# The opening of a two-block transformer kernel: x in three transfers, chunks ahead of the squares, five panels on banks of their own

## The chip, the cores and the metric

The kernel runs on one core of a Trainium2 chip. The metric is device time in microseconds (us) of one execution, as the median of several runs. One more execution was taken by the hardware profiler; the times below the table come from that one. Engines: PE is TensorE's matrix multiplication and PEld its weight load, DVE is VectorE, ACT ScalarE, POOL GpSimd, SP SyncE, which here only issues transfers.

## The reference

Two blocks run one after the other on 512 rows of width 1024, in float32. The first block is a mixer of four kinds (short convolution, dilated attention, forgetting attention, pooling), a cross attention to a memory, and a feed-forward layer with a convolution. The second is a gated spatial mixer, a differential attention and two gated feed-forward layers. What the change touches is the first layer's input projection:

```python
def rms_norm(t, g):
    tf = t.astype(jnp.float32)
    y = tf * lax.rsqrt(jnp.mean(tf * tf, axis=-1, keepdims=True) + RMS_EPS)
    return (y * g.astype(jnp.float32)).astype(t.dtype)
...
        xn = rms_norm(h, g_mix[l])
        proj = xn @ w_in[l]
        pa, pb, pc, pd = jnp.split(proj, [3 * G, 6 * G, 9 * G + N_GROUP_HEADS], axis=-1)
        ya = short_conv_mixer(pa, w_sconv[l])
        yb = dilated_mixer(pb, cos, sin)
```

## The kernel before, in words

**Split products.** Every float32 product is made of three matmuls: each operand is kept as a high half (`w_hi`, `xg_hi`), rounded by ScalarE, and a low half (`w_lo`, `xg_lo`), the rest, made by VectorE; `product` (L413 to L415) multiplies high by high, high by low and low by high into one bank.

**Weights.** They come as a stream of units of 128 x 1024 (512 KB). SyncE loads unit u into `w_raw[u % 2]` (L378) when VectorE has split unit u - 2. `split(u)` on ScalarE (L920) makes `w_hi` and waits until TensorE has finished unit u - 2 (`used`); `split(u)` on VectorE (L1412) makes `w_lo` behind it and counts `w_ready`, for which TensorE waits. There are two slots of each, so a unit can be split only while TensorE works on the one ahead of it.

**The input projection.** x lies transposed, as eight chunks of 128 x 512. The norm's gain goes into the chunks (`xg_hi`, L936 on ScalarE, `xg_lo`, L1418 on VectorE); its reciprocal root comes at the end. A *panel* is one unit times the eight chunks, 24 matmuls into one PSUM bank. There are 17 panels, on banks 0 and 1 in turn, and then four units of values. `scaled` (L1433, VectorE) evacuates a panel: it multiplies the bank by `r_cols`, the reciprocal root, and counts `w_in["evacuated"]`. A panel waits for the evacuation of the panel two ahead of it.

**The opening.** SyncE issues five transfers: parameters, chunks 0 to 3 of x, unit 0, chunks 4 to 7, unit 1 (L359 to L363). ScalarE waits for the first half of x, issues the load of the constants `con`, and then makes for each chunk its `xg_hi` and its square (L943), with the split of unit 0 behind the first. `squares` has two buffers, so a square waits for POOL's add of the one two ahead (`summed`, L2071). TensorE waits for `con`, multiplies panel 0 chunk by chunk, sums the squares over the partitions by a matmul with ones (`square_sums`, L433 and L436, banks 2 and 3), and goes on with panel 1. ScalarE takes the root of the sums (L961), VectorE the reciprocal (L1425), which both panels' evacuations need; only behind the first evacuation does VectorE split unit 2, for panel 2.

**Beside the panels.** VectorE makes the rotation's angles in eleven steps (L1508 to L1518), which stand between its evacuations; POOL starts the short convolution (L2094 to L2101) when panels 0 to 3 are evacuated.

## Time and profile before

| | |
|---|---|
| median of 3 runs | 2020.64 us (2019.9 to 2020.92) |
| the profiled execution | 2024.0 us, of which the span from first to last instruction is 2021.5 us |
| busy, share of the span | PE 96%, PEld 78%, DVE 53%, ACT 41%, POOL 13% |
| mean granted TensorE clock | 0.965 |

The span is the part of the execution that the trace shows; what lies around it is 2.5 us. A timeline row gives start, duration, engine, line, operation, what is written and what is read, and in brackets the idle time of the engine ahead of it with what ended it. Matmuls are pipelined, so their durations overlap; the pitch from start to start is what one costs. A row that ends in x7 stands for seven instructions in a row, with the time from the start of the first to the end of the last.

### The profile page before, as it was taken

To read this page: it belongs to the slowest core of one execution; us is meant where nothing else is said; L and a number is where in the kernel's file an instruction comes from. 1 tells how busy PE (TensorE), PEld (TensorE's weight loads), DVE (VectorE), ACT (ScalarE), POOL (GpSimd) and SP (SyncE) were. 2 spreads that over 40 slices of the span, in tenths; PEclk is the share of its full clock that TensorE was granted. 3 is DMA by queue.
4 is the path that set the end of the run, shared out by engine and by line. 5 is a ranking of instruction groups with operands and counts; after the bars stand their busy time and mean duration, and the time that the engine had idled before them with its cause. 6 is when DMAs were issued, how large, how long until landed. Compare 5 with 4: busy or idle time off the path is not lost.

```text
span 2021.5 us, 25376 instructions
## 1 busy us (share of the span) xinstructions
PE 1931.2 (96%) x8818; PEld 1572.5 (78%) x8818; DVE 1069.5 (53%) x1531; ACT 819.9 (41%) x1216; POOL 259.3 (13%) x206
## 2 busy tenths in 40 slices
PE   6998899899999999999999999999998999999998
PEld 5866788678888878888788888887776578888886
DVE  6666647547777622746644443254776364444323
ACT  4226435435454521552444442144555244444212
POOL 3803202011000000400200000022542020000001
PEclk9998999899999999998999999999997799999998
DMA  4231222112222232221223222323110023223222
GB/s 159 94 104 42 74 84 90 46 63 94 93 93 93 97 111 93 93 92 56 94 93 99 95 97 95 103 93 100 57 52 32 22 84 104 93 93 102 95 93 83
DMA packets 59111, 174.41 MB, mean 86 GB/s; under 512 B 5416, under 2 KB 19880, under 8 KB 58800
## 3 DMA queue, kind: packets, MB, share of 16 engines
q1 hardware_dynamic: 57696, 169.50, 25.3%
q10 hardware_dynamic: 1024, 2.94, 0.4%
q0 software_dynamic: 336, 1.25, 0.2%
q8 instruction: 34, 0.56, 0.1%
q14 instruction: 21, 0.17, 0.0%
HBM read 171.57 MB, written 2.10 MB: 86 GB/s over the span
## 4 chain that ended last, share of the span: by engine, by line
PE 80%; DVE 8%; issue 5%; ACT 4%; POOL 1%; DVEq 0%; DMA 0%; ACTq 0%; POOLq 0%; SPq 0%
PE ps L413 25%; PE ps L414 25%; PE ps L415 25%; ACT w_hi L920 2%; DVE conv_a L1794 1%; DVE conv_g L1794 1%; PE ps L822 1%; DVE w_lo L1412 1%; DVE r_cols L1425 1%; PE ps L884 1%; PE ps L833 1%; POOL square_sum L2071 1%; DVE at_e L2003 1%; DVE up_g L1433 1%; PE ps L582 0%
## 5 line engine op out<-in xcount | busy, mean ns | idle before, releaser
L1412 DVE TENSOR_TENSOR w_lo<-w_raw,w_hi 128x1024 fp32r<-128x1024 f32 x302 | 379.2, 1256 | 511.6 <-ACT w_hi L920 511.3
L413 PE MATMUL ps<-xg_hi,w_hi 128*128 128x512 f32 (+1 forms) x1448 | 566.9, 392 | 27.2 <-DMA con<-in_consts 13.6
L414 PE MATMUL ps<-xg_lo,w_hi 128*128 128x512 f32 (+1 forms) x1448 | 559.5, 386 | 0.0
L415 PE MATMUL ps<-xg_hi,w_lo 128*128 128x512 f32 (+1 forms) x1448 | 559.3, 386 | 0.0
L920 ACT ACTIVATE w_hi<-w_raw 128x1024 fp32r<-128x1024 f32 x302 | 317.7, 1053 | 582.3 <-PE ps L415 576.2
L413 PEld LDWEIGHTS ps<-xg_hi,w_hi 128*128 128x128 f32 x1448 | 274.3, 189 | 95.2 <-DVE w_lo L1412 15.8
L415 PEld LDWEIGHTS ps<-xg_hi,w_lo 128*128 128x128 f32 x1448 | 274.1, 189 | 54.9
L414 PEld LDWEIGHTS ps<-xg_lo,w_hi 128*128 128x128 f32 x1448 | 274.4, 190 | 53.7 <-issue 1.0
L413 PE MATMUL ps<-hid_hi,w_hi 128*128 (+1 forms) x528 | 206.2, 390 | 3.8 <-DVE w_lo L1412 3.8
L414 PE MATMUL ps<-hid_lo,w_hi 128*128 (+1 forms) x528 | 206.1, 390 | 0.0
L415 PE MATMUL ps<-hid_hi,w_lo 128*128 (+1 forms) x528 | 206.1, 390 | 0.0
L2068 POOL COPY square_sum<-squares 128x512 f32<-128x512 f32 x7 | 4.3, 618 | 1045.4 <-ACT squares L943 1045.4
L413 PEld LDWEIGHTS ps<-hid_hi,w_hi 128*128 128x128 f32 x528 | 99.5, 189 | 25.4 <-issue 4.2
L415 PEld LDWEIGHTS ps<-hid_hi,w_lo 128*128 128x128 f32 x528 | 99.5, 189 | 20.7
L414 PEld LDWEIGHTS ps<-hid_lo,w_hi 128*128 128x128 f32 x528 | 99.4, 188 | 20.5
L2071 POOL TENSOR_TENSOR square_sum<-square_sum,squares 128x512 f32<-128x512 f32 x49 | 78.7, 1607 | 62.7 <-ACT squares L943 61.9
L413 PE MATMUL ps<-w_hi,xg_hi 128*128 128x512 f32 x192 | 78.7, 410 | 4.7 <-DVE xa_k L1433 1.9
L415 PE MATMUL ps<-w_hi,xg_lo 128*128 128x512 f32 x192 | 76.1, 396 | 0.0
L414 PE MATMUL ps<-w_lo,xg_hi 128*128 128x512 f32 x192 | 76.0, 396 | 0.0
L1433 DVE TENSOR_TENSOR conv_a<-ps,r_cols 128x512 f32<-128x512 f32 x44 | 30.4, 692 | 78.7 <-PE ps L415 78.7
L1418 DVE SCALAR_TENSOR_TENSOR xg_lo<-x,par,xg_hi 128x512 fp32r<-128x512 f32 x56 | 66.7, 1208 | 9.3 <-ACT xg_hi L936 9.3
L936 ACT ACTIVATE xg_hi<-x,par 128x512 fp32r<-128x512 f32 x56 | 40.4, 722 | 58.8 <-DVE x L1456 58.8
(319 smaller groups left out, 2637.3 us busy)
## 6 DMA issues: line engine op xcount, KB each, us to landing
w_raw<-in_weights SPq DMA_DIRECT2D x315, 512.0 KB, 3.3
x<-in_x_cols SPq DMA_DIRECT2D x2, 1024.0 KB, 6.9
out_cols<-result SPq DMA_DIRECT2D x8, 256.0 KB, 2.2
squares<-in_mem_cols ACTq DMA_DIRECT2D x1, 512.0 KB, 3.9
sp_w<-in_spatial ACTq DMA_DIRECT2D x1, 512.0 KB, 3.6
sp_b<-in_spatial_bias ACTq DMA_DIRECT2D x1, 512.0 KB, 4.5
dil<-in_dil_table POOLq DMA_DIRECT2D x1, 448.0 KB, 6.5
alibi<-in_alibi_table ACTq DMA_DIRECT2D x1, 448.0 KB
```

The lines of the kernel that those rows point to most:

```text
L413: nc.tensor.matmul(to, wh, xh, start=start, stop=False)
L414: nc.tensor.matmul(to, wh, xl, start=False, stop=False)
L415: return nc.tensor.matmul(to, wl, xh, start=False, stop=stop)
L822: mm = nc.tensor.matmul(ps[:, 2 * (n % 2) + h, 0:w], q_[rows, block_], k_[rows, 0:w], start=k == 0, stop=k == 2)
L833: mm = nc.tensor.transpose(ps[:, 4 + n % 2, j * P:(j + 1) * P], at3["e"][:, 2 * (n % DIFF_SLOTS), j * P:(j + 1) * P], ident)
L920: nc.scalar.activation(w_hi[:, u % 2, :], w_raw[:, u % 2, :], ACT.Copy).then_inc(w_hi_ready, 1)
L936: nc.scalar.activation(xg_hi[:, c, :], x[:, c, :], ACT.Copy, scale=column(gain, c)).then_inc(xg_hi_ready, 1)
L1412: nc.vector.tensor_tensor(w_lo[:, u % 2, :], w_raw[:, u % 2, :], w_hi[:, u % 2, :].bitcast(F32), ALU.subtract).then_inc(w_ready, 1)
L1418: nc.vector.scalar_tensor_tensor(out=xg_lo[:, c, :], in0=x[:, c, :], scalar=column(gain, c), in1=xg_hi[:, c, :].bitcast(F32), op0=ALU.mult ...
L1433: return nc.vector.tensor_tensor(to, ps[:, bank, 0:cols], r_cols[:] if r is None else r, ALU.mult).then_inc(signal, 1)
L1794: nc.vector.scalar_tensor_tensor(out=to[:], in0=src[:, k:S + k], scalar=column("w_ffconv", at(k * 2 * FC + s * FC, i, 1)), in1=to[:], op0= ...
L2071: nc.gpsimd.tensor_tensor(sums[:], sums[:], squares[:, c % 2, :], ALU.add).then_inc(summed, 1)
```

## The change

It has five parts.

1. x comes in three transfers: chunks 0 and 1, then unit 0, then chunks 2 and 3, then chunks 4 to 7.
2. ScalarE first runs a small copy of 16 columns that POOL has zeroed, with its table load ahead of it. Then it makes all eight `xg_hi`, with the split of unit 0 behind the first and the load of the constants behind the second, then splits unit 1, and only then makes the eight squares, with the splits of units 2 and 3 among them and that of unit 4 behind them.
3. VectorE splits units 1 to 3 right behind the chunks and unit 4 ahead of the reciprocal.
4. TensorE runs panels 0 to 4 on banks 0, 1, 4, 5 and 6, with no wait for an evacuation. It waits for the constants and sums the squares behind panel 2. Panel 5 waits until two panels are evacuated; the later ones go on banks 0 and 1 in turn as before. VectorE evacuates panels 0 to 4 in a row ahead of the first rotation steps; from panel 3 on the split of unit p + 2 stands behind the evacuation of panel p.
5. The two gated feed-forward layers share one set of semaphores, whose counts go on from the first layer to the second; the waits are the same ones.

The core of the diff:

```diff
@@ -359,4 +362,5 @@
             sp.dma_start(par[:], params).then_inc(loads["input"], 16)
-            sp.dma_start(x[:, 0:KC // 2, :], x_cols[:, 0:KC // 2, :]).then_inc(loads["input"], 16)
+            sp.dma_start(x[:, 0:2, :], x_cols[:, 0:2, :]).then_inc(loads["input"], 16)
             sp.dma_start(w_raw[:, 0, :], weights[0]).then_inc(w_loaded[0], 16)
+            sp.dma_start(x[:, 2:KC // 2, :], x_cols[:, 2:KC // 2, :]).then_inc(loads["second"], 16)
             sp.dma_start(x[:, KC // 2:, :], x_cols[:, KC // 2:, :]).then_inc(loads["rest"], 16)
...
@@ -349,2 +349,5 @@
+        OPENING_BANKS = (0, 1, 4, 5, 6)
+        OPENING = len(OPENING_BANKS)
+
         ROWS = {"mix": 0, "first": 1, "a": 2, "kv": 3}
...
@@ -504,12 +509,18 @@
             u0 = FIRST["w_in"]
-            pe.wait_ge(loads["con"], 16)
-            panel(u0, None, ps[:, 0, :], xg_hi, xg_lo, 0)
-            square_sums("mix", 2, 3)
-            panel(u0 + 1, None, ps[:, 1, :], xg_hi, xg_lo)
-            with pe.Fori(0, 7) as i:
+            for p in range(OPENING):
+                panel(u0 + p, None, ps[:, OPENING_BANKS[p], :], xg_hi, xg_lo, None if p else 0)
+                if p == 2:
+                    pe.wait_ge(loads["con"], 16)
+                    square_sums("mix", 2, 3)
+            pe.wait_ge(w_in["evacuated"], 2)
+            for p in range(OPENING, OPENING + 2):
+                panel(u0 + p, None, ps[:, p % 2, :], xg_hi, xg_lo)
+            with pe.Fori(0, 4) as i:
                 for s in range(2):
-                    pe.wait_ge(w_in["evacuated"], at(s + 1, i, 2))
-                    panel(u0 + 2 + s, i, ps[:, s, :], xg_hi, xg_lo)
-            pe.wait_ge(w_in["evacuated"], 15)
-            panel(u0 + 16, None, ps[:, 0, :], xg_hi, xg_lo)
+                    p = OPENING + 2 + s
+                    pe.wait_ge(w_in["evacuated"], at(p - 1, i, 2))
+                    panel(u0 + p, i, ps[:, p % 2, :], xg_hi, xg_lo)
+            for p in (15, 16):
+                pe.wait_ge(w_in["evacuated"], p - 1)
+                panel(u0 + p, None, ps[:, p % 2, :], xg_hi, xg_lo)
...
@@ -982,10 +985,27 @@
+            act.wait_ge(small["steps"], 1)
+            nc.scalar.activation(rope["win"][:, 0:16], rope["pad"][:, 0:16], ACT.Copy)
             act.wait_ge(loads["input"], 2 * 16)
-            act.dma_start(con[:], consts).then_inc(loads["con"], 16)
-            norm_input("mix", "g_mix")
-            split(1)
-            norm_rms("mix", 2, 3)
-
             u0 = FIRST["w_in"]
-            split(u0 + 2)
+            for c in range(KC):
+                if c == 2:
+                    act.wait_ge(loads["second"], 16)
+                if c == KC // 2:
+                    act.wait_ge(loads["rest"], 16)
+                nc.scalar.activation(xg_hi[:, c, :], x[:, c, :], ACT.Copy, scale=column("g_mix", c)).then_inc(xg_hi_ready, 1)
+                if c == 0:
+                    split(u0)
+                if c == 1:
+                    act.dma_start(con[:], consts).then_inc(loads["con"], 16)
+            split(u0 + 1)
+            for c in range(KC):
+                if c >= 2:
+                    act.wait_ge(summed, c - 1)
+                nc.scalar.activation(squares[:, c % 2, :], x[:, c, :], ACT.Square).then_inc(sq_ready, 1)
+                if c == 2:
+                    split(u0 + 2)
+                if c == 6:
+                    split(u0 + 3)
+            split(u0 + 4)
+            norm_rms("mix", 2, 3)
...
@@ -993,5 +1013,5 @@
             nc.scalar.activation(lam_exp[:], lam_dot[:], ACT.Exp).then_inc(lams["exps"], 1)
-            with act.Fori(0, 4) as i:
-                split(u0 + 3, i)
-                split(u0 + 4, i)
+            with act.Fori(0, 3) as i:
+                split(u0 + 5, i)
+                split(u0 + 6, i)
...
@@ -1474,3 +1496,4 @@
                 gained("mix", "g_mix", c)
-            split(1)
+            for u in range(1, 4):
+                split(u)
...
@@ -1483,2 +1506,3 @@
             nc.vector.tensor_scalar(subln[:], column("b_subln"), 1.0 - LAMBDA_INIT, None, ALU.mult).then_inc(lams["dots"], 1)
+            split(4)
             norm_r("mix", True)
...
@@ -1486,10 +1510,8 @@
             u0 = FIRST["w_in"]
-            dve.wait_ge(used, u0 + 1)
-            scaled(mix["proj"][:, 0, :], 0, w_in["evacuated"])
-            split(u0 + 2)
-            def input_panel(s, i):
-                dve.wait_ge(used, at(u0 + 2 + s, i, 2))
-                scaled(chunk(mix["proj"], at(1 + s, i, 2)), 1 - s, w_in["evacuated"])
-                split(u0 + 3 + s, i)
+            def input_panel(p):
+                dve.wait_ge(used, u0 + p + 1)
+                scaled(mix["proj"][:, p, :], OPENING_BANKS[p] if p < OPENING else p % 2, w_in["evacuated"])
+                if p >= 3:
+                    split(u0 + p + 2)
...
@@ -1506,3 +1528,4 @@
             ang, turns, red = rope["ang"][:], rope["turns"][:], rope["red"][:]
-            input_panel(0, None)
+            for p in range(OPENING):
+                input_panel(p)
             step(nc.vector.tensor_copy(ang, rope["pos"][:]), rot["steps"])
...
@@ -1512,3 +1535,3 @@
             step(nc.vector.scalar_tensor_tensor(out=red, in0=turns, scalar=-TURN_1, in1=ang, op0=ALU.mult, op1=ALU.add), rot["steps"])
-            input_panel(1, None)
+            input_panel(OPENING)
             for part in (TURN_2, TURN_3, TURN_4):
...
@@ -1518,5 +1541,4 @@
             step(nc.vector.tensor_scalar(ang, ang, -1.0, math.pi / 2, ALU.mult, ALU.add), rot["steps"])
-            with dve.Fori(1, 4) as i:
-                for s in range(2):
-                    input_panel(s, i)
+            for p in range(OPENING + 1, 9):
+                input_panel(p)
             dve.wait_ge(lams["exps"], 1)
...
@@ -2072,2 +2094,3 @@
+            nc.gpsimd.memset(rope["pad"][:, 0:16], 0.0).then_inc(small["steps"], 1)
             pool.wait_ge(loads["input"], 2 * 16)
...
@@ -886,6 +897,6 @@
-            st = ffn_stages["gu1"]
+            st = ffn_stages["gu"]
             hidden("gu1", "ffn1", st, 4)
-            into_residual("down1", FC, 6, ffn["hi"], ffn["lo"], st["hid"], lambda k: k + 1,
-                          {0: (r_ready, NORM["ffn1"] + 1), 6: (st["scaled"], 2 * FC - 1), 7: (st["scaled"], 2 * FC)})
+            into_residual("down1", FC, 6, ffn["hi"], ffn["lo"], st["hid"], lambda k: FC + k + 1,
+                          {0: (r_ready, NORM["ffn1"] + 1), 6: (st["scaled"], 4 * FC - 1), 7: (st["scaled"], 4 * FC)})
```

What moves on the engines is shown at three places. **ScalarE's opening**, before (the pair of `xg_hi` and `squares` goes on for all eight chunks) and in the changed kernel, where other line numbers hold; `win<-pad` is the small copy, `w_hi` a split:

```order
L984 DMA con<-in_consts 128x687
L936 ACT_TABLE_LOAD
L936 ACTIVATE xg_hi<-x,par 128x512
L943 ACTIVATE squares<-x 128x512
L920 ACTIVATE w_hi<-w_raw 128x1024
L936 ACTIVATE xg_hi<-x,par 128x512
```

```order
L987 ACT_TABLE_LOAD
L987 ACTIVATE win<-pad 128x16
L995 ACTIVATE xg_hi<-x,par 128x512
L931 ACTIVATE w_hi<-w_raw 128x1024
L995 ACTIVATE xg_hi<-x,par 128x512
L999 DMA con<-in_consts 128x687
L995 ACTIVATE xg_hi<-x,par 128x512 x6
L931 ACTIVATE w_hi<-w_raw 128x1024
L1004 ACTIVATE squares<-x 128x512 x3
L931 ACTIVATE w_hi<-w_raw 128x1024
L1004 ACTIVATE squares<-x 128x512 x4
```

The squares stand behind all chunks and the split of unit 1, and the load of the constants behind the second chunk.

**VectorE from the last chunks to the first evacuations**, before and now; `w_lo` is a split, the four ISA rows and the two behind them are small preparations, RECIPROCAL `r_cols` is the reciprocal root and `proj<-ps,r_cols` an evacuation:

```order
L1418 SCALAR_TENSOR_TENSOR xg_lo<-x,par,xg_hi 128x512 x7
L1412 TENSOR_TENSOR w_lo<-w_raw,w_hi 128x1024
L1480 ISA lam_in,lam_dot<-lam_in 128x64
L1480 ISA lam_dot 128x1
L1480 ISA lam_in,lam_dot<-lam_in 128x64
L1480 ISA lam_dot 128x1
L1481 TENSOR_TENSOR par<-par 128x8
L1483 TENSOR_SCALAR subln<-par 128x1
L1425 RECIPROCAL r_cols<-square_sum 128x512
L1428 RECIPROCAL r_rows<-rms_rows 128x4
L1433 TENSOR_TENSOR proj<-ps,r_cols 128x512
L1412 TENSOR_TENSOR w_lo<-w_raw,w_hi 128x1024
```

```order
L1432 TENSOR_TENSOR w_lo<-w_raw,w_hi 128x1024 x3
L1503 ISA lam_in,lam_dot<-lam_in 128x64
L1503 ISA lam_dot 128x1
L1503 ISA lam_in,lam_dot<-lam_in 128x64
L1503 ISA lam_dot 128x1
L1504 TENSOR_TENSOR par<-par 128x8
L1506 TENSOR_SCALAR subln<-par 128x1
L1432 TENSOR_TENSOR w_lo<-w_raw,w_hi 128x1024
L1445 RECIPROCAL r_cols<-square_sum 128x512
L1448 RECIPROCAL r_rows<-rms_rows 128x4
L1453 TENSOR_TENSOR proj<-ps,r_cols 128x512 x4
L1432 TENSOR_TENSOR w_lo<-w_raw,w_hi 128x1024
```

Three more splits have moved ahead of the reciprocal; behind it four evacuations follow each other before the next split.

**VectorE at the rotation's steps**, before and now; `ang`, `turns` and `red` are the steps:

```order
L1433 TENSOR_TENSOR proj<-ps,r_cols 128x512
L1412 TENSOR_TENSOR w_lo<-w_raw,w_hi 128x1024
L1508 CAST ang<-pos 128x512
L1509 TENSOR_SCALAR ang<-ang,par 128x512
L1510 TENSOR_SCALAR turns<-ang 128x512
L1511 TENSOR_SCALAR turns<-turns 128x512
L1512 SCALAR_TENSOR_TENSOR red<-turns,ang 128x512
L1433 TENSOR_TENSOR proj<-ps,r_cols 128x512
L1412 TENSOR_TENSOR w_lo<-w_raw,w_hi 128x1024
L1515 SCALAR_TENSOR_TENSOR red<-turns,red 128x512 x3
L1516 TENSOR_SCALAR red<-red 128x512
```

```order
L1453 TENSOR_TENSOR proj<-ps,r_cols 128x512
L1432 TENSOR_TENSOR w_lo<-w_raw,w_hi 128x1024
L1531 CAST ang<-pos 128x512
L1532 TENSOR_SCALAR ang<-ang,par 128x512
L1533 TENSOR_SCALAR turns<-ang 128x512
L1534 TENSOR_SCALAR turns<-turns 128x512
L1535 SCALAR_TENSOR_TENSOR red<-turns,ang 128x512
L1453 TENSOR_TENSOR proj<-ps,r_cols 128x512
L1432 TENSOR_TENSOR w_lo<-w_raw,w_hi 128x1024
L1538 SCALAR_TENSOR_TENSOR red<-turns,red 128x512 x3
L1539 TENSOR_SCALAR red<-red 128x512
L1540 SCALAR_TENSOR_TENSOR ang<-red 128x512
```

The first five steps stood behind the evacuation of panel 1 and stand behind that of panel 4; the next six stood behind panel 2's and stand behind panel 5's.

## Rows read from the trace of the kernel before

**Rows 1.** Windows: us, busy us per engine (instructions), granted clock, DMA share, GB/s.

```profile
17.64:23.87 6.23, 4.53 (x16) 2.48 (x15) 6.23 (x4) 3.50 (x6) 5.80 (x5) 1.00 0.00 0
23.87:25.64 1.77, 1.77 (x10) 1.29 (x11) 1.46 (x7) 0.00 (x0) 0.00 (x0) 1.00 0.00 0
33.15:50.00 16.85, 16.85 (x74) 13.97 (x75) 11.39 (x18) 2.31 (x3) 3.72 (x2) 1.00 0.39 125
```

**Rows 2.** Timeline of TensorE (start us, us, engine, line, op), 13 to 34 us.

```profile
13.63 0.79 PE L413 MATMUL ps<-xg_hi,w_hi 128*128 128x512 f32 x1 [13.63 <-DMA con<-in_consts]
...
17.21 0.63 PE L415 MATMUL ps<-xg_hi,w_lo 128*128 128x512 f32 x1
17.64 0.48 PE L413 MATMUL ps<-xg_hi,w_hi 128*128 128x512 f32 x1
...
33.15 0.50 PE L413 MATMUL ps<-xg_hi,w_hi 128*128 128x512 f32 x1 [1.79 <-DVE w_lo L1412]
```

**Rows 3.** Timeline of ScalarE, two splits of weights while the panels run.

```profile
38.93 1.06 ACT L920 ACTIVATE w_hi<-w_raw 128x1024 fp32r<-128x1024 f32 x1 [6.48 <-PE ps L415]
44.37 1.06 ACT L920 ACTIVATE w_hi<-w_raw 128x1024 fp32r<-128x1024 f32 x1 [4.38 <-PE ps L415]
```

**Rows 4.** Timeline of VectorE in the opening.

```profile
9.27 0.75 DVE L1418 SCALAR_TENSOR_TENSOR xg_lo<-x,par,xg_hi 128x512 fp32r<-128x512 f32 x1 [9.27 <-ACT xg_hi L936]
10.65 1.23 DVE L1412 TENSOR_TENSOR w_lo<-w_raw,w_hi 128x1024 fp32r<-128x1024 f32 x1 [0.62 <-ACT w_hi L920]
11.79 10.89 DVE L1418 SCALAR_TENSOR_TENSOR xg_lo<-x,par,xg_hi 128x512 fp32r<-128x512 f32 x7
...
31.27 0.69 DVE L1433 TENSOR_TENSOR proj<-ps,r_cols 128x512 f32<-128x512 f32 x1
```

**Rows 5.** Timeline of POOL: adds of squares, first and last of the convolution.

```profile
11.83 11.99 POOL L2071 TENSOR_TENSOR square_sum<-square_sum,squares 128x512 f32<-128x512 f32 x7 [1.34 <-ACT squares L943]
...
46.14 2.15 POOL L2094 TENSOR_TENSOR pad<-proj 128x512 f32<-128x512 f32 x1 [22.27 <-DVE proj L1433]
...
56.41 2.31 POOL L2101 TENSOR_TENSOR proj<-proj,win 128x512 f32<-128x512 f32 x1
```

**Rows 6.** Timeline of SyncE: the second and the last of five transfers.

```profile
1.17 0.42 SPq L360 DMA_DIRECT2D x<-in_x_cols  x1
...
2.58 0.71 SPq L363 DMA_DIRECT2D w_raw<-in_weights  x1
```

**Rows 7.** DMA issues 1.17 to 2.58 us in order: KB each, us to landing.

```profile
x<-in_x_cols SPq DMA_DIRECT2D x1, 1024.0 KB, 5.5
w_raw<-in_weights SPq DMA_DIRECT2D x1, 512.0 KB, 6.3
x<-in_x_cols SPq DMA_DIRECT2D x1, 1024.0 KB, 8.3
w_raw<-in_weights SPq DMA_DIRECT2D x1, 512.0 KB, 10.8
```

**Rows 8.** Timeline of ScalarE in the opening, from the load of the constants on.

```profile
6.70 0.39 ACTq L984 DMA_DIRECT2D con<-in_consts  x1
...
8.43 0.72 ACT L936 ACTIVATE xg_hi<-x,par 128x512 fp32r<-128x512 f32 x1
9.05 0.61 ACT L943 ACTIVATE squares<-x 128x512 f32<-128x512 f32 x1
9.57 1.04 ACT L920 ACTIVATE w_hi<-w_raw 128x1024 fp32r<-128x1024 f32 x1
```

**Rows 9.** DMA queue of SyncE, 9.5 to 10.5 us: packets, MB, share.

```profile
q1 hardware_dynamic: 91, 0.35, 85.7%
```

**Rows 10.** Timeline of VectorE: the first and the last of six rotation steps.

```profile
41.16 2.14 DVE L1515 SCALAR_TENSOR_TENSOR red<-turns,red 128x512 f32<-128x512 f32 x3
...
44.53 0.43 DVE L1518 TENSOR_SCALAR ang<-ang 128x512 f32<-128x512 f32 x1
```

**Rows 11.** Windows, a stretch of the first attention.

```profile
144.10:168.00 23.90, 16.59 (x50) 9.66 (x51) 13.67 (x38) 14.66 (x38) 7.11 (x12) 0.50 0.20 65
```

More of the change, by code:

```diff
@@ L298, in column @@
             return par[rows, bass.ds(AT[name] + c, 1)]
-        loads = stage("loaded", "input", "rest", "con", "early", "tables", "mem", "spatial", "alibi")
+        loads = stage("loaded", "input", "second", "rest", "con", "early", "tables", "mem", "spatial", "alibi")
         N_EARLY, N_TABLES = 2, 3
@@ L333, in bass_two_blocks @@
         ffn_stages = {"up": stage("up", "scaled", "tapped", "steps", "gated", "product", "hid_hi", "hid", "zero"),
-                      "gu0": stage("gu0", "scaled", "gated", "product", "hid_hi", "hid"),
-                      "gu1": stage("gu1", "scaled", "gated", "product", "hid_hi", "hid")}
+                      "gu": stage("gu", "scaled", "gated", "product", "hid_hi", "hid")}
+        GATED = {"gu0": 0, "gu1": FC}
         a_in = stage("a_in", "scaled", "u", "v", "steps", "v_sq", "std", "normed", "v_hi", "v_lo",
@@ L925, in norm_input @@
                 for c in range(KC):
-                    if n == 0:
-                        if c == 1:
-                            split(0)
-                        if c == 0:
-                            act.wait_ge(loads["input"], 2 * 16)
-                        if c == KC // 2:
-                            act.wait_ge(loads["rest"], 16)
-                    else:
-                        act.wait_ge(x_ready, KC * (n - 1) + c + 1)
+                    act.wait_ge(x_ready, KC * (n - 1) + c + 1)
                     if not finals_only:
@@ L1471, in _ @@
                     split(0)
+                if c == 2:
+                    dve.wait_ge(loads["second"], 16)
                 if c == KC // 2:
@@ L1922, in swiglu @@
             def swiglu(name, norm, base):
[L1923 removed]
+                st, done = ffn_stages["gu"], GATED[name]
                 norm_r(norm)
@@ L2079, in _ @@
             sum_squares("mix")
-            counted = [0]
+            counted = [1]
             def step(ins):
@@ L2086, in step @@
                 pool.wait_ge(small["steps"], counted[0])
-            step(nc.gpsimd.memset(rope["pad"][:, 0:16], 0.0))
+            pool.wait_ge(small["steps"], 1)
             u = rope["pad"]
```

20 lines of the change are left out of this document (10 added, 10 removed).

## The prediction

> **What bounds the kernel now.** I read the busy shares first: TensorE is busy for 96% of the span, so the time moves only if TensorE starts earlier, waits less or does less. Then the busy time by stretches: from 33.15 us it works without a break (16.85 of 16.85 us), while in 17.64 to 23.87 us it works 4.53 of 6.23 us, and the 1.77 us after that are the square sums [rows 1]. So the waits to look at lie ahead of 33.15 us. TensorE's own timeline says what ends them: the first matmul starts at 13.63 us, when the constants land, and the third panel at 33.15 us, after the low half of its weights [rows 2]. Matmuls start 0.43 us apart up to 17.64 us (17.21 to 17.64). After that a panel takes 5.44 us, read from two splits that each follow a finished panel (38.93 and 44.37 us) [rows 3]; that is 0.227 us for each of its 24 matmuls. The two pitches are those of the lower and the upper level of the clock, 1.2 and 2.4 GHz.
>
> Why panel 0 ran from 13.63 to 23.7 us: on VectorE the first `xg_lo` takes 0.75 us, the next seven take 10.89 us together, 1.56 each [rows 4]. Beside them POOL adds squares, seven adds in 11.99 us, 1.71 each [rows 5]. ScalarE makes a chunk, its square, the next chunk, and a square waits for an add, so all three engines step at POOL's pace. Then the sum, the square root and the reciprocal stand ahead of the first evacuation at 31.27 us [rows 4], and the split of unit 2 stands behind that.
>
> **The change, part by part.** The sum is a schedule of the new opening up to the start of panel 5, against the same point before: 33.15 + 3 x 5.44 = 49.5 us.
>
> *Loads.* SyncE issued x's first half at 1.17 us and the last of the five transfers at 2.58; from issue to landing the two halves of x took 5.5 and 8.3 us, unit 0 6.3 and unit 1 10.8 [rows 6, 7]. With issues 0.47 us apart they land at 6.7, 10.4, 7.9 and 13.4 us. They land by the bytes ahead of them in one queue. Now unit 0 has only the parameters and half of the first half ahead, so it ends the same bytes that x's first half ended: I take 6.7 us for it. Bounds: 7.9 us (nothing gained) and 5.5 us (as if only its own 512 KB counted, by the 5.5 us of a 1 MB transfer). Chunks 2 and 3 take its old place, 7.9 us; the second half and unit 1 stay at 10.4 and 13.4. One more transfer costs SyncE 0.47 us, in time in which it waits anyway. Chunks 0 and 1 land well ahead of unit 0, about 4.7 us; the first table load goes into the wait for them and costs nothing.
>
> *ScalarE and VectorE to the first matmul.* A chunk takes 0.62 us of ScalarE (8.43 to 9.05), a split 1.04 us [rows 8]. Split of unit 0: 6.8 to 7.8 us. VectorE's half takes 1.23 us [rows 4]: 7.95 to 9.2. TensorE no longer waits for the constants here, so it starts at **9.2 us** (8.0 to 10.4 by the bounds). The constants are now asked for near 8.4 us and needed at 27 us: nothing.
>
> *Panel 0.* ScalarE makes chunks 1 to 3 from 7.8 us on and 4 to 7 from 10.4 to 13.1; without POOL's adds VectorE follows each at 0.75 us and ends at 13.9. TensorE wants chunk 7 only near 15.9, so it runs without a gap: 4.0 us at the lower level as before (13.63 to 17.64), then 15 matmuls at 0.227, 7.4 us in all, to 16.6 us. The length of the slow start is not sure: were it gone, 1.9 us less; were all 24 matmuls at 0.43, 3.0 us more. I take what the trace shows.
>
> *Panels 1 and 2.* Unit 1 is split on ScalarE from 13.4 to 14.5 us and on VectorE to 15.8: ahead of 16.6, no wait. Unit 2 is split when panel 0 has ended, with nearly 5 us in hand. Panel 2 ends at 16.6 + 10.9 = 27.5 us.
>
> *Squares.* They begin at 14.4 us. POOL's adds can start at 15.8; at the old 1.71 us each they end at 27.8, 0.3 us late. Only two splits of VectorE fall beside them in place of seven chunks, so I take less than that pace and no wait, and keep 0.5 us for the range. Sums on TensorE: 1.77 us, to 29.3.
>
> *Panels 3 and 4* run on banks of their own to 29.3 + 10.9 = 40.1 us. Their units are split at about 24 and 30 us. The root and the reciprocal come behind unit 4's split; from the end of the sums to the first evacuation took 31.27 - 25.64 = 5.6 us, so it is now at 34.9 us, and panel 5, which needs two evacuations, finds them at 36.3. The wait that TensorE had there is under panels 3 and 4; if the reciprocal came 4 us later it would show.
>
> **Sum:** panel 5 starts at 9.2 + 7.4 + 10.9 + 1.77 + 10.9 = 40.1 us instead of 49.5, **9.3 us less**. What follows goes by finished panels, so I let it move as a whole. The shared counters of the two gated layers are the same waits with other numbers: nothing. The profiled execution took 2024.0 us, so its like would take 2014.7; the median of the runs is 3.4 us lower, and 2020.64 - 9.3 = **2011.3 us**.
>
> **The rivals.** *The other queues cut in.* POOL's five loads wait for the first part of x, so they are now asked for some 2 us earlier (4.7 us, not 6.7). Against it: between 9.5 and 10.5 us SyncE's queue still had 85.7% of the DMA engines' time [rows 9], though ScalarE had asked for the constants at 6.70 us [rows 8] and POOL for its loads right after. If it were half and half from 8.8 us, x's second half would land at 12.0 and unit 1 near 15.0; its split would end 0.8 us behind panel 0 and the squares 0.9 us behind panel 2: 7.6 us gained, **2013.0**. The Trainium skill speaks for this rival: "DMA: Bandwidth & Descriptors", "Queues, rings and completion order", has each DMA engine take turns between queues with work, packet by packet; by it the sum would be 2013.0, and the 85.7% only partly bears it out.
>
> *Rope steps beside POOL.* Panel 3's evacuation releases POOL's convolution, seven instructions from 46.14 to 58.72 us [rows 5]. Six rope steps took 41.16 to 44.96 us [rows 10], before it. Now the convolution starts at 37 us and ends near 49.6, and these steps come behind panel 5, from 48 us; then evacuation 6 and the split for panel 8 at 53.8 us, which TensorE wants at 40.1 + 3 x 5.44 = 56.4. That is 2.6 us in hand. If POOL held on and steps and splits doubled, as `xg_lo` did (0.75 to 1.56), the split would come at 60 us: 3.6 us lost, **2014.9**. The Trainium skill's "SBUF — State Buffer", "SBUF: two separate sides", says that VectorE with two SBUF inputs and GpSimd shut each other out for a whole instruction; by that rule a step waits for one POOL instruction at most, and it agrees with the 1.56 us beside 1.71.
>
> *Given back.* If the next long wait behind the panels hung on something that comes at a fixed time, the gain would end there: **2020.6**. Against it: no load but the weights is still under way by then, and these follow the splits.
>
> *Slower: the clock stays low.* From 144.1 to 168.0 us TensorE was busy 16.59 of 23.90 us at a granted clock of 0.50 [rows 11], so an early, thinly fed start could stay at the lower level. Each matmul costs 0.20 us more there, so 46 more of them eat 9.3 us: the change loses if the clock is still low near the middle of panel 2, about 33 us. If it stays low for all five opening panels, 111 matmuls cost 22.5 us, and the time is 2020.64 + 13 = **2034**. Against it: the clock rose 4.0 us after the first matmul before, and stayed up through the gaps that followed.
>
> *Earlier still:* unit 0 lands at 5.5 us: 1.2 us more, **2010**.
>
> **How the numbers follow.** Forecast 0.57, the other queues 0.17, rope steps 0.08, earlier 0.06, given back 0.07, slow clock 0.05. The range of 2009 to 2015 takes in the first four and the bounds of start, clock and sums, which hardly all fall one way. A measurement here tells 0.2%, 4 us, from no change: faster 0.88, same 0.07, slower 0.05.
>
> **What the profile would show.** Right: first matmul near 9.2 us; `xg_lo` at 0.75 us or less, none waited for by TensorE; no wait ahead of panels 1 to 4; the reciprocal under panels 3 and 4; panel 5 near 40 us. Wrong: a wait of TensorE for `xg_lo` or unit 1's `w_lo` (queues), for `square_sum` (POOL), for `w_lo` ahead of panel 8 (rope), matmul starts 0.43 us apart beyond some 14 us (clock), or a kernel end that moves less than panel 5 does.

## The result, and the profile after

| | before | after |
|---|---|---|
| median, run side by side | 2021.16 us (10 runs) | 2016.32 us (10 runs) |
| ratio, 95% interval | | 0.997, 0.996 to 0.9979 |
| profiled execution, its span | 2024.0, 2021.5 us | 2016.18, 2014.0 us |
| start of panel 5 in it | 49.6 us | 43.9 us |

The ratio is worth 6.1 us of 2021 (4.2 to 8.1); one disturbed execution of 6963 us stands outside it. The forecast was 9.3 us and 2011.3; the time lies above the range's upper end of 2015.0. So the direction and the schedule hold, and the size does not: the forecast put no wait for the sums of the squares, and there is one. Panel 5 starts 5.7 us earlier instead of 9.3, and the gain, read at instructions that both programs share, stays at 5.7 us up to 150 us. Behind that the two profiled executions come nearer and draw apart again, between 2.8 and 7.2 us at ScalarE's table loads: in the attention stages the granted clock differs from place to place (0.83 before at 400 to 420 us, 0.69 after in the stretch of 20 us that stands for it), and the times of one kernel spread by about as much (2013.84 to 2017.55 us after). So the opening is compared by its rows, not by the time of one execution.

ScalarE's timeline of the kernel after, in the opening:

```profile
5.96 0.72 ACT L995 ACTIVATE xg_hi<-x,par 128x512 fp32r<-128x512 f32 x1 [3.71 <-DMA x<-in_x_cols]
7.24 1.06 ACT L931 ACTIVATE w_hi<-w_raw 128x1024 fp32r<-128x1024 f32 x1 [0.56 <-DMA w_raw<-in_weights]
...
11.37 2.56 ACT L995 ACTIVATE xg_hi<-x,par 128x512 fp32r<-128x512 f32 x4 [1.24 <-DMA x<-in_x_cols]
15.02 1.06 ACT L931 ACTIVATE w_hi<-w_raw 128x1024 fp32r<-128x1024 f32 x1 [1.09 <-DMA w_raw<-in_weights]
15.98 1.14 ACT L1004 ACTIVATE squares<-x 128x512 f32<-128x512 f32 x2
...
44.10 1.06 ACT L931 ACTIVATE w_hi<-w_raw 128x1024 fp32r<-128x1024 f32 x1 [4.38 <-PE ps L419]
```

Each bracket names what was late. The first chunks land at 5.96 us (forecast 4.7), unit 0 at 7.24 (6.7), the second half at 11.4 (10.4), and unit 1 at 15.0 (13.4): ScalarE stands idle for it for 1.09 us, and the squares stand behind that split. The last row is the split of unit 6, which follows panel 4; before, the same split stood at 49.81 us.

TensorE's timeline of the kernel after:

```profile
9.61 0.80 PE L417 MATMUL ps<-xg_hi,w_hi 128*128 128x512 f32 x1 [9.61 <-DVE w_lo L1432]
...
14.47 0.41 PE L419 MATMUL ps<-xg_hi,w_lo 128*128 128x512 f32 x1
...
17.48 0.41 PE L417 MATMUL ps<-xg_hi,w_hi 128*128 128x512 f32 x1
...
28.18 0.39 PE L419 MATMUL ps<-xg_hi,w_lo 128*128 128x512 f32 x1
29.59 1.10 PE L437 MATMUL ps<-square_sum,con 128*128 128x512 f32 x2 [1.02 <-POOL square_sum L2093]
...
31.33 0.57 PE L417 MATMUL ps<-xg_hi,w_hi 128*128 128x512 f32 x1
31.69 0.63 PE L418 MATMUL ps<-xg_lo,w_hi 128*128 128x512 f32 x1
32.12 0.63 PE L419 MATMUL ps<-xg_hi,w_lo 128*128 128x512 f32 x1
...
35.06 0.39 PE L417 MATMUL ps<-xg_hi,w_hi 128*128 128x512 f32 x1
```

The start is at 9.61 us instead of 13.63 [rows 2], and no row up to 28.18 has a bracket: neither the chunks, nor `con`, nor the splits of units 1 and 2 hold TensorE up. Panel 0 takes 7.87 us, with starts 0.43 us apart up to 14.47. Then come two losses that the sum did not hold: TensorE waits for POOL's sum of squares, and behind the sums the matmuls start 0.43 us apart again up to about 34.7.

The stretches of the kernel after in windows (us; busy us and instructions per engine; granted clock; DMA share; GB/s):

```profile
17.48:28.41 10.93, 10.93 (x49) 8.84 (x48) 4.73 (x3) 5.47 (x8) 9.91 (x8) 1.00 0.29 96
28.41:29.59 1.18, 0.16 (x2) 0.04 (x1) 1.18 (x3) 0.93 (x1) 1.03 (x1) 1.00 0.30 38
29.59:31.33 1.74, 1.74 (x11) 1.26 (x11) 1.39 (x5) 0.13 (x1) 0.00 (x0) 1.00 0.70 275
31.33:35.06 3.73, 3.73 (x12) 2.91 (x11) 1.50 (x1) 3.47 (x5) 0.00 (x0) 0.54 0.48 145
```

Panels 1 and 2 take 10.93 us and the sums 1.74, as forecast. The wait is 1.18 us. The last stretch has a granted clock of 0.54, the lower level of 1.2 GHz for nearly all of it, where the same matmuls take some 2.04 us at the upper one: 1.69 us lost.

The chain of waits of the kernel after shows POOL behind unit 1 (start us, us, what):

```profile
3.27 11.73 DMA w_raw<-in_weights
15.02 1.06 ACT w_hi L931
16.08 0.53 ACT squares L1004
16.66 1.16 POOL square_sum L2090
17.97 1.30 POOL square_sum L2093
...
20.84 2.09 POOL square_sum L2093
...
27.36 2.08 POOL square_sum L2093
29.59 1.10 PE ps L437 x2
```

The chain that sets the time of the sums starts at unit 1's load. Five adds take about 1.30 us and two take 2.09 and 2.08. Those two stand beside VectorE's splits, whose rows say the same from the other side.

VectorE's timeline of the kernel after:

```profile
19.46 2.32 DVE L1432 TENSOR_TENSOR w_lo<-w_raw,w_hi 128x1024 fp32r<-128x1024 f32 x1 [2.12 <-ACT w_hi L931]
26.00 2.31 DVE L1432 TENSOR_TENSOR w_lo<-w_raw,w_hi 128x1024 fp32r<-128x1024 f32 x1 [4.22 <-ACT w_hi L931]
...
36.95 2.48 DVE L1453 TENSOR_TENSOR proj<-ps,r_cols 128x512 f32<-128x512 f32 x4
...
49.53 1.40 DVE L1534 TENSOR_SCALAR turns<-turns 128x512 f32<-128x512 f32 x1
50.97 1.66 DVE L1535 SCALAR_TENSOR_TENSOR red<-turns,ang 128x512 f32<-128x512 f32 x1
...
53.27 1.22 DVE L1432 TENSOR_TENSOR w_lo<-w_raw,w_hi 128x1024 fp32r<-128x1024 f32 x1
```

A split takes 1.23 us alone [rows 4] and 2.3 beside an add. The reciprocal's consumers are four evacuations at 36.95 us, well ahead of panel 5 at 43.9: the wait of before [rows 2] is hidden, as forecast. The last three rows are two of the first five rotation steps, now beside POOL's convolution, and the split of unit 7 behind them. The five steps up to there take 5.2 us where they took 2.6; that split ends at 54.5 us, and panel 7 wants it at 54.8.

### The profile page after: what moved, and what is told of

It is laid out like the page before. It is cut to its first block, busy times and chain, and to the rows that moved or that the text cites. A ratio compares the mean times of both kernels' runs of the same rounds, so it can differ in the third digit from the quotient of the medians.

```text
span 2014.0 us, 25336 instructions
## 1 busy us (share of the span) xinstructions
PE 1930.8 (96%) x8818; PEld 1574.5 (78%) x8818; DVE 1071.2 (53%) x1531; ACT 820.8 (41%) x1217; POOL 259.6 (13%) x206
## 4 chain that ended last, share of the span: by engine, by line
PE 81%; DVE 8%; issue 5%; ACT 4%; POOL 1%; DMA 1%; DVEq 0%; ACTq 0%; SPq 0%; POOLq 0%
PE ps L417 26%; PE ps L418 25%; PE ps L419 25%; ACT w_hi L931 2%; DVE conv_a L1816 1%; DVE conv_g L1816 1%; PE ps L833 1%; DVE r_cols L1445 1%; DVE w_lo L1432 1%; PE ps L895 1%; PE ps L844 1%; POOL square_sum L2093 1%; DMA w_raw<-in_weights 1%; DVE at_e L2025 1%; DVE up_g L1453 1%
## 5 line engine op out<-in xcount | busy, mean ns | idle before, releaser
L1438 DVE SCALAR_TENSOR_TENSOR xg_lo<-x,par,xg_hi 128x512 fp32r<-128x512 f32 x56 | 60.7, 1100 | 7.5 <-ACT xg_hi L995 7.5
L1318 ACT ACTIVATE hid_hi<-hid 128x512 f32 x44 | 27.8, 633 | 89.0 <-DVE hid L1955 89.0
```

The costliest lines, as they stand in the source:

```text
L1318: nc.scalar.activation(ffn["hi"][:, bass.ds(at(0, i, 1), 1), :].rearrange("p a n -> p (a n)"), ffn["h"][:], ACT.Copy).then_inc(st["hid_hi" ...
L1438: nc.vector.scalar_tensor_tensor(out=xg_lo[:, c, :], in0=x[:, c, :], scalar=column(gain, c), in1=xg_hi[:, c, :].bitcast(F32), op0=ALU.mult ...
```

## The experiments

The theory was: the missing 3.7 us are POOL's sums, late because unit 1 lands late, and the clock behind that wait; the rest is the start and its slow stretch. The rivals were: the new parts need one another less than they seem (one of them carries the gain), the third transfer is to blame, or the profiled execution of the kernel after was an unlucky one. The mark in all of them is ScalarE's split of unit 6 (44.10 after, 49.81 before).

**The changed kernel again.** No edit.

> The changed kernel itself, a second look. Mark: the start of ScalarE's split of unit 6, which follows the end of panel 4 (49.81 us before, 44.10 after, 40.4 by the forecast). Theory: the 3.7 us that are missing at the mark are 0.4 of a later start, 0.5 of a longer slow start, 1.2 of TensorE's wait for the squares and 1.7 of matmuls at 0.43 us behind that wait. Then the wait of about 1.0 us is there again, and the slow matmuls behind it too, or they are absent and the mark is near 42.4. Rival (a chance event of that one run): wait below 0.3 us and mark near 41.

It took 2015.48 us. TensorE's timeline of this execution:

```profile
29.71 1.10 PE L437 MATMUL ps<-square_sum,con 128*128 128x512 f32 x2 [1.01 <-POOL square_sum L2093]
...
31.45 0.48 PE L417 MATMUL ps<-xg_hi,w_hi 128*128 128x512 f32 x1
31.77 0.39 PE L418 MATMUL ps<-xg_lo,w_hi 128*128 128x512 f32 x1
...
53.10 0.39 PE L419 MATMUL ps<-xg_hi,w_lo 128*128 128x512 f32 x1
53.61 0.50 PE L417 MATMUL ps<-xg_hi,w_hi 128*128 128x512 f32 x1
```

The wait for the sums is back (1.01 us of idle time), the slow matmuls behind it are not: 0.3 us after the first one the next starts. The mark is at 42.65. So the wait belongs to the kernel and the 1.7 us behind it do not always. A new loss shows in the last two rows: panel 7 starts 0.51 us after the matmul ahead of it instead of 0.23, since the split of unit 7 stands behind the rotation steps.

**The change in five more timed runs**, in a later series:

> The changed kernel once more, timed on the same chip as the two below. Theory: TensorE waits 1.0 us for the sums, and the low clock behind that wait comes in some executions only, so that the opening's gain is 5.7 us in one look and 7.2 in another; times 5.5 to 7 us under the kernel before, 2 to 4 us over six panels. Rival (the 9.3 us of the forecast are there and one of the earlier measurements was off): 2013 us or less.

Median 2013.89 us (2012.43 to 2016.61) beside 2021.64 before, ratio 0.9965 (0.9951 to 0.9979), 7.1 us. Its profiled execution has the wait for the sums again (0.66 us of idle time), no slow matmuls behind it, and the mark at 42.50. So of what is missing at the mark, 1.5 us belong to the first profiled execution and the rest to the kernel. Whether the timed runs of the first series share those 1.5 us is not shown: the two intervals overlap (4.2 to 8.1 us and 4.2 to 9.9).

**POOL's five loads behind x's last part.** After, they were issued from 6.24 us on (6.97 before), and unit 1's at 3.27 (2.58 before):

```diff
-            pool.wait_ge(loads["input"], 2 * 16)
+            pool.wait_ge(loads["rest"], 16)
             pool.dma_start(rope["pos"][:], positions).then_inc(loads["early"], 16)
```

> POOL's five loads wait for x's second half instead of its first two chunks. Theory (the other queues cut in): x's second half lands near 10.4 to 10.9 us and unit 1 near 13.5 (11.4 and 15.0 in the changed kernel), the squares start near 14.5 instead of 15.98, TensorE waits at most 0.3 us for the sums, no matmul behind them is slow, and the mark (ScalarE's split of unit 6) is near 41.3 instead of 44.1. Rival (the third transfer itself delays what stands behind it): landings within 0.3 us of 11.4 and 15.0, wait and mark as in the changed kernel.

It took 2014.5 us. ScalarE's timeline of this kernel:

```profile
13.60 1.04 ACT L931 ACTIVATE w_hi<-w_raw 128x1024 fp32r<-128x1024 f32 x1
14.54 1.13 ACT L1004 ACTIVATE squares<-x 128x512 f32<-128x512 f32 x2
```

Unit 1's load was under way 10.0 us instead of 11.7 (issued at 3.06 us here, at 3.27 after), so its split has no idle time ahead of it any more. The queues show why: from 11.5 to 12.5 us SyncE's queue had 28.6% of the DMA engines' time after, beside 38.9% for POOL's and 34.9% for ScalarE's with `con`; here it has 60.8%, and POOL's none yet. The squares start 1.4 us earlier, TensorE's sums follow panel 2 without a wait (28.84 and 29.07 us, from start to start), and no slow stretch stands behind. The last add ends 1.0 us earlier (28.47 against 29.45 us); the rest of the vanished wait is luck, as a slow start of 6.1 us made panel 2 end 0.7 us later. The second half of x took 8.5 us against 8.8, which is less than it varies. The mark is at 41.93, in spite of that slow start.

**x in two transfers** instead of three:

```diff
-            sp.dma_start(x[:, 0:2, :], x_cols[:, 0:2, :]).then_inc(loads["input"], 16)
+            sp.dma_start(x[:, 0:KC // 2, :], x_cols[:, 0:KC // 2, :]).then_inc(loads["input"], 16)
             sp.dma_start(w_raw[:, 0, :], weights[0]).then_inc(w_loaded[0], 16)
-            sp.dma_start(x[:, 2:KC // 2, :], x_cols[:, 2:KC // 2, :]).then_inc(loads["second"], 16)
```

> x's first half comes in one transfer again, all else as in the change. Theory (POOL's loads, which follow the first transfer, are what delays the rest): unit 0 lands at 7.9 us and TensorE starts near 10.4 (9.6), but POOL asks 1.7 us later, the second half lands at 10.4, unit 1 at 13.4, the squares start near 14.5 and TensorE's wait for them is gone; mark near 42, ahead of the changed kernel's 44.1. Rival (the third transfer is worth its earlier start): start 10.4, wait and slow matmuls as before, mark near 45.

It took 2014.61 us, mark 42.11. Unit 0 lands at 7.7 us and TensorE starts at 10.12, 0.4 to 0.5 us later than in the three profiled executions of the change. But the second half lands at 10.2 us and unit 1, which is now issued 0.7 us earlier, at 12.0, and the wait for the sums is gone. The theory had POOL ask 1.7 us later and unit 1 land at 13.4; POOL asked only 0.5 us later (6.78 us instead of 6.24), and unit 1 landed 3.0 us earlier. So the third transfer has a part in the delay besides POOL's loads, and how the two share it is not shown. In these executions the half microsecond that the third transfer gains at the start costs as much or more at the sums.

**The squares ahead of unit 1's split**, two of them:

```diff
-            split(u0 + 1)
...
+                if c == 1:
+                    split(u0 + 1)
```

> The changed kernel with the first two squares ahead of unit 1's split on ScalarE, which waits for unit 1 to land there anyway (1.1 us). Theory: POOL starts adding some 1.5 us earlier and TensorE's wait for the sums (1.0 us) is gone, but POOL's first adds meet VectorE's half of unit 1's split, which takes up to 2.3 us instead of 1.23 and ends behind panel 0: panel 1 starts up to 1 us late. Mark between 41.8 and 42.7. Rival (no such meeting): w_lo of unit 1 at 1.23 us, mark 1.2 us under the changed kernel's with the same slow start.

It took 2015.59 us. TensorE's timeline of this kernel:

```profile
18.39 0.50 PE L417 MATMUL ps<-xg_hi,w_hi 128*128 128x512 f32 x1 [1.12 <-DVE w_lo L1433]
```

and VectorE's:

```profile
16.36 1.98 DVE L1433 TENSOR_TENSOR w_lo<-w_raw,w_hi 128x1024 fp32r<-128x1024 f32 x1 [1.02 <-ACT w_hi L931]
```

The wait for the sums goes and another comes in its place: unit 1's split, behind the first squares on ScalarE, now stands beside an add on VectorE (1.98 us instead of 1.23), so panel 1 waits for 1.12 us. The mark is at 42.27. This wait had no slow matmuls behind it.

**The order of the chunks alone**, on the kernel before (its banks, its splits, its waits for evacuations), with `con` and the sums behind panel 1:

```diff
-            pe.wait_ge(loads["con"], 16)
             panel(u0, None, ps[:, 0, :], xg_hi, xg_lo, 0)
-            square_sums("mix", 2, 3)
             panel(u0 + 1, None, ps[:, 1, :], xg_hi, xg_lo)
+            pe.wait_ge(loads["con"], 16)
+            square_sums("mix", 2, 3)
...
-            norm_input("mix", "g_mix")
+            for c in range(KC):
+                if c == KC // 2:
+                    act.wait_ge(loads["rest"], 16)
+                nc.scalar.activation(xg_hi[:, c, :], x[:, c, :], ACT.Copy, scale=column("g_mix", c)).then_inc(xg_hi_ready, 1)
+                if c == 0:
+                    split(0)
             split(1)
+            for c in range(KC):
+                if c >= 2:
+                    act.wait_ge(summed, c - 1)
+                nc.scalar.activation(squares[:, c % 2, :], x[:, c, :], ACT.Square).then_inc(sq_ready, 1)
```

> The kernel before with one part of the change: ScalarE makes all eight chunks and the split of unit 1 ahead of the squares, and TensorE sums the squares behind panel 1, with the constants waited for there; two banks, two transfers and all later splits as before. Theory: the squares end near 29 us, TensorE waits for them some 4 to 5 us behind panel 1 (which ends near 25), and the reciprocal, the first evacuation and unit 2's split follow only then: panel 2 starts near 38.5 us instead of 33.15, the kernel is about 5 us slower than before, and matmuls behind the wait are 0.43 us apart for a while, as in the changed kernel. Rival (chunks ahead are what the change gains by): panel 2 starts ahead of 33 us.

It is slower than before: 2028.61 us (6 runs) beside 2022.05 (17), ratio 1.0029 (1.0017 to 1.0041). TensorE's timeline of this kernel:

```profile
11.77 0.80 PE L413 MATMUL ps<-xg_hi,w_hi 128*128 128x512 f32 x1 [11.77 <-DVE w_lo L1421]
...
28.20 1.80 PE L433 MATMUL ps<-square_sum,con 128*128 128x512 f32 x2 [3.83 <-POOL square_sum L2080]
...
38.86 0.79 PE L413 MATMUL ps<-xg_hi,w_hi 128*128 128x512 f32 x1 [7.37 <-DVE w_lo L1421]
```

and its windows:

```profile
28.20:31.50 3.30, 3.29 (x10) 2.22 (x10) 0.00 (x0) 0.00 (x0) 0.00 (x0) 0.54 0.00 0
31.50:38.86 7.36, 0.00 (x0) 0.00 (x0) 5.26 (x5) 5.50 (x7) 0.00 (x0) 0.50 0.00 0
38.86:42.00 3.14, 3.14 (x7) 2.48 (x8) 3.04 (x6) 0.00 (x0) 0.00 (x0) 0.50 0.56 174
```

TensorE starts 1.9 us earlier and then waits for POOL (3.83 us) and for the root, the reciprocal and the split behind them (7.37): panel 2 comes at 38.86 us where it came at 33.15 [rows 2]. The granted clock is 0.54 in the sums, which take 3.3 us for it, and 0.50 in the second wait and behind it. Chunks ahead of the squares only move the squares to where nothing covers them.

**The old order in the new opening**: the banks and transfers of the change, but on ScalarE each square again behind its chunk, and the splits of units 1 to 4 behind the last square:

```diff
-            split(u0 + 1)
-            for c in range(KC):
...
-                if c == 2:
-                    split(u0 + 2)
-                if c == 6:
-                    split(u0 + 3)
-            split(u0 + 4)
+            for u in range(1, 5):
+                split(u0 + u)
```

> The changed kernel with each square made right behind its chunk again, and units 1 to 4 split behind the eighth; transfers, banks, early table and VectorE's order as in the change. Theory: chunks come at POOL's pace again, panel 0 ends near 22 us instead of 17.5, but no wait for the sums: the mark (ScalarE's split of unit 6) near 46 us, against 44.10 and 42.65 in two looks at the changed kernel and 49.81 before. So banks and early splits are worth some 4 us by themselves, the chunks' order 2 to 3 on top. Rival (the banks only move the wait): mark near 49.

2020.36 us (10 runs) beside 2022.05, ratio 0.9992 (0.9982 to 1.0001); the mark is at 48.15, 1.7 us ahead of before, where some 4 us were expected. The eight `xg_lo` keep the adds' pace (seven in 11.26 us, close to [rows 4]), and then TensorE waits 1.26 us for unit 1's split and runs at the lower level behind that wait. The window of this kernel:

```profile
22.64:26.50 3.86, 3.86 (x10) 3.07 (x11) 1.16 (x1) 0.00 (x0) 0.00 (x0) 0.58 0.58 186
```

So the banks with the old order gain next to nothing, and the order alone loses 7.2 us at the same marks; together they gain 5.7 to 7.3 in the profiled executions of the change. Neither part carries the gain by itself.

**The small copy left out** (in it ScalarE's table is loaded early):

```diff
-            act.wait_ge(small["steps"], 1)
-            nc.scalar.activation(rope["win"][:, 0:16], rope["pad"][:, 0:16], ACT.Copy)
             act.wait_ge(loads["input"], 2 * 16)
```

> The changed kernel without ScalarE's small first copy, so that the table is loaded when x is there. Theory: the 1.28 us of the load lie behind the landing of chunks 0 and 1 (near 5.9 us), the first chunk starts near 7.2, unit 0's split near 7.9 and TensorE near 10.3 instead of 9.6 to 9.7: 0.6 us, as unit 0 lands only at 7.2 anyway. Rival (the load is hidden by unit 0's landing): start at 9.7 or earlier.

It took 2013.07 us, with the first matmul at 9.31 us, so the 0.6 us that the theory feared did not come. ScalarE's timeline of this kernel:

```profile
0.74 1.28 ACT L993 ACT_TABLE_LOAD   x1 [0.74 <-PEq L2360]
5.50 0.72 ACT L993 ACTIVATE xg_hi<-x,par 128x512 fp32r<-128x512 f32 x1 [3.48 <-DMA x<-in_x_cols]
```

The table load runs at 0.74 us without the copy, ahead of the wait for x. What held it up before was the issue of `con` at 6.70 us [rows 8], which stood ahead of it. So the copy buys nothing; moving the issue of `con` is what lets the load run early. The wait for the sums is there again (0.70 us).

**Six panels ahead of the evacuations**, the sums behind panel 3, and the rotation steps spread in four portions behind the evacuations of panels 5 to 8 (the core of the edit):

```diff
-        OPENING_BANKS = (0, 1, 4, 5, 6)
+        OPENING_BANKS = (0, 1, 4, 5, 6, 7)
...
-                if p == 2:
+                if p == 3:
                     pe.wait_ge(loads["con"], 16)
...
+            split(u0 + 5)
             norm_rms("mix", 2, 3)
...
+            input_panel(6)
             step(nc.vector.tensor_scalar(turns, turns, -ROUNDER, None, ALU.add), rot["steps"])
...
-            input_panel(OPENING)
             for part in (TURN_2, TURN_3, TURN_4):
+                if part == TURN_3:
+                    input_panel(7)
```

> The sums of the squares stand behind panel 3 instead of panel 2, six panels have banks of their own (bank 7 added), units 5 and 6 are split ahead of the reciprocal and behind the second evacuation, and the eleven rotation steps stand behind the evacuations of panels 5 to 8 in four portions. Theory: the squares are ready 4 us ahead, TensorE does not wait for them, the clock stays up, and ScalarE's split of unit 7, which follows panel 5, starts near 46.8 us (49.54 in the changed kernel, 55.25 before): about 2.7 us less than the changed kernel, near 2013 us, 8.4 less than before. Rival (the sums themselves bring the clock down, not the wait): slow matmuls behind the sums again, split of unit 7 near 48.5, under 1.2 us gained on the changed kernel.

2012.79 us (5 runs) beside 2022.74, ratio 0.9949 (0.9936 to 0.9963). TensorE's timeline of this kernel:

```profile
10.59 0.79 PE L417 MATMUL ps<-xg_hi,w_hi 128*128 128x512 f32 x1 [10.59 <-DVE w_lo L1434]
...
34.96 1.02 PE L437 MATMUL ps<-square_sum,con 128*128 128x512 f32 x2
```

Every load landed about 1 us later in this execution (unit 0 at 8.2 us), so it starts at 10.59. Even so the sums have no bracket, nothing is slow behind them, and panel 7 does not wait. The split of unit 7 is at 47.82 us, where it stood at 55.25 before and 49.54 after.

**Six panels, unit 0 ahead of the first chunks**, with POOL's loads late as well; unit 0's split moves ahead of the chunks with it (the core of the edit, on the kernel with six panels):

```diff
-            sp.dma_start(x[:, 0:2, :], x_cols[:, 0:2, :]).then_inc(loads["input"], 16)
             sp.dma_start(w_raw[:, 0, :], weights[0]).then_inc(w_loaded[0], 16)
+            sp.dma_start(x[:, 0:2, :], x_cols[:, 0:2, :]).then_inc(loads["input"], 16)
...
-            pool.wait_ge(loads["input"], 2 * 16)
+            pool.wait_ge(loads["rest"], 16)
```

> Six panels as in the earlier experiment, and besides unit 0 is loaded and split ahead of chunks 0 and 1, and POOL's loads wait for x's second half. Theory: unit 0 lands near 6.0 us (where chunks 0 and 1 did), its split is done near 8.2, and the first matmul waits for the first chunk instead, near 9.1 us where the loads start as in the changed kernel (9.61); no wait for the sums. The split of unit 7 near 46.3 us (47.82 with six panels alone, of which 0.9 was a late first load), time 0.5 to 1 us under six panels alone. Rival (the start is set by the bytes of both transfers, whatever their order): first matmul at 9.6 or later, no gain on six panels.

2012.62 us (5 runs), ratio 0.9952 (0.9938 to 0.9966). ScalarE's timeline of this kernel:

```profile
5.47 1.06 ACT L931 ACTIVATE w_hi<-w_raw 128x1024 fp32r<-128x1024 f32 x1 [3.23 <-DMA w_raw<-in_weights]
8.17 0.72 ACT L996 ACTIVATE xg_hi<-x,par 128x512 fp32r<-128x512 f32 x1 [1.64 <-DMA x<-in_x_cols]
```

Unit 0 is there 1.8 us earlier than after, the chunks 2.2 us later, and the first matmul is at 9.91 us. So the rival holds, and the order gains nothing that shows on six panels alone (2012.79 us): what starts TensorE is the second of the two transfers, whichever it is.

**Six panels, POOL's loads late**, x's order as in the change: the two lines on POOL's wait alone.

> Six panels, with POOL's loads behind x's second half besides. Theory: the sums have 4 us in hand in either case, so the later loads are worth only what panel 1 waits for unit 1: at most 0.4 us; no wait for the sums, no wait ahead of panel 7, time within 1 us of six panels alone, 8 to 9 us under the kernel before. Rival (unit 1 sets the opening): over 1 us less than six panels alone.

2011.72 us (5 runs, 2011.18 to 2013.51) beside 2021.64 before and 2013.89 for the change, timed beside it, ratio to before 0.9952 (0.9938 to 0.9966): the best median of the study, though it and the other two with six panels lie within 1.1 us of one another. The split of unit 7 is at 46.54 us, a gain of 8.71, which the later marks keep up to 150 us.

## Why the prediction was wrong, step by step

The table takes the forecast's 9.3 us and takes off what each profiled execution of the five-panel kernels with the new order lost (us, from the starts on TensorE's timeline).

| profiled execution | start after 9.2 | panel 0 over 7.4 | wait for unit 1 | wait for the sums | slow behind it | 9.3 less these | read at the mark |
|---|---|---|---|---|---|---|---|
| after | 0.41 | 0.47 | 0 | 1.18 | 1.69 | 5.6 | 5.71 |
| after, again | 0.51 | 0.14 | 0.26 | 1.17 | 0 | 7.2 | 7.16 |
| after, timed again | 0.47 | 0.80 | 0 | 0.82 | 0 | 7.2 | 7.31 |
| copy left out | 0.11 | 0.75 | 0 | 0.86 | 0 | 7.6 | 7.70 |
| POOL's loads late | 0.52 | 1.07 | 0 | 0 | 0 | 7.7 | 7.88 |
| two transfers | 0.92 | 0.85 | 0 | 0 | 0 | 7.5 | 7.70 |
| squares first | 0.28 | 0.24 | 1.27 | 0 | 0 | 7.5 | 7.54 |

The last two columns agree within 0.2 us in all seven, so the schedule is the right one and its terms are mis-sized.

1. *Loads: unit 0 by the bytes ahead of it, start at 9.2.* Late by up to 0.5 us with three transfers and five panels, by 1.0 and 1.4 in two executions with six panels, where 10.59 us lies beyond the bound of 10.4. The landing of the same transfers varied by 1 us between executions, which one trace of before could not show.
2. *Panel 0 in 7.4 us.* No chunk is waited for, as forecast. The 4.0 us at the lower level were one draw: over all kernels it lasted 3.1 to 6.1 us. The bounds held it (at most 3.0 us more), the centre did not.
3. *Squares: "less than that pace and no wait".* This is the step that failed: its term of 0 measured 0.8 to 1.2 us in all four executions of this order, and in the first one the fall of the clock behind that wait cost 1.69 us more. The forecast had the adds from 15.8 to 27.8 us at the old pace and bet on a shorter one. They are shorter, 1.64 us on the mean against 1.71, because only those beside a split are drawn out; but they begin at 17.97: unit 1 came 1.6 us late, and POOL's first copy lies beside a split too (1.15 us). Since panel 2 ends 0.9 us late itself, 1.2 us of it show. The chain of waits shows the order. That unit 1's landing is the cause, and POOL's loads a cause of that, is shown by moving these back: squares 1.4 us earlier, last add 1.0 us earlier, wait gone.
4. *The other queues cut in* was told as a rival, at 0.17, and its landing of unit 1 "near 15.0" is what came, though POOL asked only 0.7 us earlier than before and not 2. The 85.7% of [rows 9] spoke against it and was read at the wrong time: it shows the second of x's halves under way, and the queues divide behind it. With three transfers and POOL's loads early, unit 1 landed 3.2 to 3.8 us behind that half in seven executions; with POOL's loads late, 1.8 to 2.1 us in three. With two transfers it was 3.0 us before and 1.8 and 2.0 in two experiments, with POOL's loads asked for at 6.8 to 7.3 us, so POOL's loads are not the whole of it. The Trainium skill, "DMA: Bandwidth & Descriptors", "Queues, rings and completion order", has each DMA engine take turns between the queues that hold work; by unit 1 the trace agrees (28.6% and 38.9% of the time for the two queues at 11.5 to 12.5 us), by x's second half hardly.
5. *Clock.* The rival had the early start stay at the lower level. It did not. What came, in one execution of four, is a fall behind the wait for the sums, 1.69 us. It stands behind waits in the kernels with the old order and with the chunks alone as well. In no execution without such a wait did the matmuls behind the sums slow down; but waits of 0.8 to 1.3 us without a fall are there too. What decides it stays open.
6. *Panels 3 and 4 hide the reciprocal.* Right: the evacuations begin at 36.95 us (forecast 34.9), and panel 5 starts at 43.9 without a wait.
7. *What follows goes by finished panels.* Right to 0.6 us. The rotation rival priced the six later steps, ahead of the split for panel 8. These took the same 3.8 us as before. It was the first five, ahead of the split for panel 7, that lie beside the convolution, and the prediction had not laid them there: 2.6 us became 5.2 after and 6.4 in the next two profiled executions of the change, and panel 7 (with a little at panel 8) lost up to 0.6 us in the executions whose opening was faster. In the first one 0.3 us were in hand, as panel 5 was late there. By the Trainium skill, "SBUF — State Buffer", "SBUF: two separate sides", VectorE with two SBUF inputs and GpSimd shut each other out for a whole instruction; the fifth step, which reads two tiles, agrees (1.66 us where it took 0.69 before, beside a convolution instruction of 1.35).

The time could leave the range because its terms were taken as independent and mostly as alternatives. Unit 1's landing, the adds and the clock behind the wait hang together, and in the first profiled execution start, panel 0, sums and clock all went one way: 0.41 + 0.47 + 1.18 + 1.69 = 3.75 us. The runs of the change gave 6.1 us in the first series and 7.1 in the second, whose median of 2013.89 lies inside the range; its profiled executions gave 5.7 to 7.3 at the mark. So leaving the range may in part be bad luck, and missing 9.3 was not: that needed every uncertain term at its favourable end.

## What to carry to other kernels

Where work is moved behind something else, price it at the landing of the last thing that it now stands behind, and ask of every wait whose condition the change eases which other engine's transfers it lets go earlier: here 1.2 MB of POOL's shared the DMA engines with a weight unit, and the wait that followed cost more than the smaller first transfer gained. Look for cover in panels, not in tenths: a sixth panel ahead of the evacuations, with the sums one panel later and the rotation steps spread, had no wait, no fall of the clock behind it and no late split in three profiled executions, at no cost that shows. And let rivals add up where one delays the other, instead of giving each a chance of its own.
